# A hybrid decoder layer: the second norm's output made feature-major by transposing DMAs

### What is the reference?

```python
x1 = x + rmsnorm(einsum('bld,de->ble', m, w_out), g_post_mix)     # D = 2048
h2 = rmsnorm(x1, g_pre_ffn)
up = einsum('bld,df->blf', h2, w_up)                              # 2 x 5632 columns
c  = causal_dwconv(concat([conv_buf, up]), conv_w, conv_b)
val, gate = c[..., :D_FF], c[..., D_FF:]
f  = einsum('blf,fd->bld', gelu(gate) * val, w_down)
y  = x1 + rmsnorm(f, g_post_ffn)
```

### What does the change do?

The norm weight of the second norm comes as a third row of `gvec`, broadcast to all partitions (`GF`), and VectorE multiplies it and the reciprocal onto `x1` in one instruction that writes `bb`; ScalarE's scaling is gone. SyncE then issues one transposing DMA for each of tiles 1 to 9, from `bb` to `h2T`, on the queue that also stores `x1` and loads `x`. The context tile of two rows is still transposed by TensorE. A row of `h2T` has 1168 columns instead of 1154, and the first 14 are skipped, so that tiles 1 to 9 begin at multiples of 32 bytes. Up-projection units wait for the DMAs of their tiles; the unit list no longer has the transposes of tile 9 in it. In the order of SyncE's program, the loads of `scT` follow the last transposing DMA.

```diff
-UNITS = [(0, 0), (0, 1), (1, 0), (1, 1), (2, 0), "h2", (2, 1), (0, 2), (1, 2), (2, 2)]
+UNITS = [(0, 0), (0, 1), (1, 0), (1, 1), (2, 0), (2, 1), (0, 2), (1, 2), (2, 2)]
...
-        h2T = V("hT", 36928, BF16, "p (k n) -> p k n", k=16)
+        h2T = V("hT", 37376, BF16, "p (k n) -> p k n", k=16)[:, :, 14:1168]
...
# tensor_program: transpose_h2(t) becomes transpose_ctx(), for tile 0 alone
-                if t > 0:
-                    transpose_h2(t - 1)
+                if t == 1:
+                    transpose_ctx()
...
-                w.wait_ge(v_h2, (3, 6, 9)[c])
+                w.wait_ge(v_h2, "ctx")
+                for t in range(3 * c + 1, 3 * c + 4):
+                    w.wait_ge(d_h2[t], "all")
...
# scalar_program
-                if t >= 2:
-                    w.wait_ge(p_h2, t - 2)
+                if t == 2:
+                    w.wait_ge(p_h2, "ctx")
+                if t > 2:
+                    w.wait_ge(d_h2[t - 2], "all")
...
-                w.wait_ge(v_b, ("rs2", t))
-                w.wait_own(a_b)
-                e.activation(out=bb[t % 2][0:nr, :], in_=bx[t % 2][0:nr, :], func=AF.Copy,
-                             scale=stat[0:nr, 43 + 4 * t:44 + 4 * t]).then_inc(a_b.h, a_b.up(("xb", t)))
...
# vector_program: evict_h2(t) becomes evict_ctx(), for tile 0 alone
-                e.tensor_tensor(out=h2T[:, :, c0:c1], in0=PSb(pb, 2).rearrange("p (k n) -> p k n", k=16)[:, :, 0:nr],
-                                in1=bc(gT[:, 1, :], 1, nr), op=ALU.mult).then_inc(v_h2.h, v_h2.up(t))
...
-                    v_b.h, v_b.up(("rs2", t)))
+                    v_b.h, v_b.up())
+                w.wait_own(v_b)
+                w.wait_ge(d_gf, "all")
+                e.scalar_tensor_tensor(out=bb[t % 2][0:nr, :], in0=bx[t % 2][0:nr, :], scalar=stat[0:nr, c + 3:c + 4],
+                                       in1=GF[0:nr, :], op0=ALU.mult, op1=ALU.mult).then_inc(
+                    v_b.h, v_b.up(("xb", t)))
...
# sync_program
-                    w.wait_ge(a_b, ("xb", t - 2))
+                    w.wait_ge(v_b, ("xb", t - 2))
...
+            e.dma_start(out=GF, in_=gvec[2].partition_broadcast(128)).then_inc(d_gf.h, d_gf.up("all", 16))
             for t in range(10):
                 if t > 0:
                     w.wait_ge(v_b, ("x1", t))
                     e.dma_start(out=x1d[t - 1], in_=bx[t % 2]).then_inc(d_x1[t % 2].h, d_x1[t % 2].up(t, 16))
+                    w.wait_ge(v_b, ("xb", t))
+                    c0, c1 = cols_of(t)
+                    e.dma_start_transpose(out=h2T[:, :, c0:c1], in_=bb[t % 2]).then_inc(
+                        d_h2[t].h, d_h2[t].up("all", 16))
                 if t + 2 < 10:
                     load_bx(t + 2)
...
-    gvec = np.stack([A_(g_post_mix), A_(g_post_ffn)], axis=0)
+    gvec = np.stack([A_(g_post_mix), A_(g_post_ffn), A_(g_pre_ffn)], axis=0)
```

More of the change, by code:

```diff
@@ L188, in build_program @@
     wdn_in = din("wdn", [4, 11, 128, 2048])
-    gvec = din("gvec", [2, D])
+    gvec = din("gvec", [3, D])
     tab_in = din("tab", [128, 520])
@@ L235, in build_program @@
         place(A["st"], B_W, ("sret", 4 * NF), ("sr", 4 * NF), ("sa", 4 * NF))
-        place(B_MISC, B_W, ("bx0", 8192), ("bx1", 8192), ("yg", 8192), ("bb0", 4096), ("bb1", 4096), ("GB", 8192))
+        place(B_MISC, B_W, ("bx0", 8192), ("bx1", 8192), ("yg", 8192), ("bb0", 4096), ("bb1", 4096), ("GB", 8192), ("GF", 8192))
         place(B_W - 16384, B_W, ("UT", 16384))
@@ L288, in build_program @@
         d_wo = [S("d_wo%d" % i) for i in range(16)]
+        d_h2 = [S("d_h2%d" % i) for i in range(10)]
+        d_gf = S("d_gf")
         d_bx = [S("d_bx%d" % i) for i in range(2)]
@@ L301, in build_program @@
                   d_np, d_sc0, d_sc, d_nc, d_misc, d_gb] + d_x + d_ht + d_wk[0] + d_wk[1] + d_qk + d_v + d_g + d_mask + d_st + d_sto
-                 + d_wo + d_bx + d_x1 + d_ut + d_up + d_dn + d_fg + d_fx + d_dx + d_y)
+                 + d_wo + d_h2 + [d_gf] + d_bx + d_x1 + d_ut + d_up + d_dn + d_fg + d_fx + d_dx + d_y)
         hT = V("hT", 40960, BF16, "p (k n) -> p k n", k=16)
@@ L364, in build_program @@
         GB = V("GB", 8192)
+        GF = V("GF", 8192)
         UT = [V("UT", 8192, BF16, "p (k n) -> p k n", boff=8192 * i, k=16) for i in range(2)]
@@ L621, in tensor_program, with transpose_ctx @@
                         release((2 * bank, 2 * bank + 1), (v_m, ("a", hp, fc, c)))
[L623 to L628, removed]
+            def transpose_ctx():
+                w.wait_ge(v_b, ("xb", CTX))
+                claim(0, 1, 2, 3)
+                pv = PSb(0, 2)
                 for kc in range(16):
[L630 to L633, removed]
+                    ins = e.transpose(out=pv[:, kc * 128:kc * 128 + 2], in_=bb[0][0:2, kc * 128:(kc + 1) * 128],
+                                      identity=identb[0:2, 0:2])
+                ins.then_inc(p_h2.h, p_h2.up("ctx"))
+                release((0, 1, 2, 3), (v_h2, "ctx"))
             for t in range(10):
@@ L649, in tensor_program @@
                 release(range(2 * base, 2 * base + 8), (v_b, ("yg", t)))
-                if t > 0:
-                    transpose_h2(t - 1)
+                if t == 1:
+                    transpose_ctx()
             k = 0
             for item in UNITS:
-                if item == "h2":
-                    transpose_h2(9)
-                    continue
                 un, c = item
@@ L1111, in vector_program, with evict_ctx @@
                             v_m.h, v_m.up(("m", hp, n)))
[L1113 to L1117, removed]
-                e.tensor_tensor(out=h2T[:, :, c0:c1], in0=PSb(pb, 2).rearrange("p (k n) -> p k n", k=16)[:, :, 0:nr],
-                                in1=bc(gT[:, 1, :], 1, nr), op=ALU.mult).then_inc(v_h2.h, v_h2.up(t))
+            def evict_ctx():
+                w.wait_ge(p_h2, "ctx")
+                e.tensor_copy(out=h2T[:, :, 0:2], in_=PSb(0, 2).rearrange("p (k n) -> p k n", k=16)[:, :, 0:2]).then_inc(
+                    v_h2.h, v_h2.up("ctx"))
             w.wait_own(v_m)
@@ L1130, in vector_program @@
                 c = 40 + 4 * t
-                if t > 0:
-                    evict_h2(t - 1)
+                if t == 1:
+                    evict_ctx()
                 w.wait_ge(a_b, ("ss", t))
@@ L1184, in act @@
                                 op=ALU.mult).then_inc(v_cv.h, v_cv.up(("act", j)))
-            evict_h2(9)
             w.wait_own(v_b)
```

### Where does the old version spend its time?

One profiled execution on the slowest core, in us unless ns is written; L12 is line 12 of the kernel. 1 busy time (PEld: TensorE's weight loads), 2 busy tenths in 40 slices (PEclk: granted clock), 3 DMA queues, 4 the chain that ended last, 5 costly groups with the idle time before them and its releaser, 6 DMA issues.

```text
span 2215.0 us, 34022 instructions; the slowest of 8 cores (2205.6 to 2215.0 us)
## 1 busy us (share of the span) xinstructions
PE 2137.0 (96%) x12816; PEld 1205.8 (54%) x12816; DVE 930.4 (42%) x1702; ACT 820.0 (37%) x1632; POOL 106.1 (5%) x204
## 2 busy tenths in 40 slices
PE   4999999999999999999999999999999999999995
PEld 2456565556565656564445555555555555444442
DVE  4755533543364336432545455555455452000023
ACT  3354521542255125413445555555555552100010
POOL 1000010001000000100000000000000001101000
PEclk9999999999999999999999999999999999999998
DMA  9846282437434644566345343333334346917459
GB/s 181 188 128 144 73 149 50 125 82 129 80 114 86 102 84 124 90 108 142 140 137 113 58 77 60 74 65 70 70 64 75 60 76 129 168 45 133 86 181 303
DMA packets 82652, 241.78 MB, mean 109 GB/s; under 512 B 7598, under 2 KB 45610, under 8 KB 68650
## 3 DMA queue, kind: packets, MB, share of 16 engines
q0 software_dynamic: 28800, 133.95, 35.5%
q1 hardware_dynamic: 51100, 96.22, 13.5%
q10 hardware_dynamic: 2592, 9.44, 1.2%
HBM read 327.63 MB, written 46.35 MB: 169 GB/s over the span
## 4 chain that ended last, share of the span: by engine, by line
PE 89%; DMA 5%; DVE 3%; ACT 1%; issue 1%; DVEq 0%; POOL 0%; ACTq 0%; SPq 0%; POOLq 0%
PE ps L668 31%; PE ps L603 17%; PE ps L684 13%; PE ps L646 6%; PE ps L475 6%; PE ps L466 5%; PE ps L484 3%; DMA arena<-x1d 1%; PE ps L449 1%; DMA arena<-wk 1%; DMA y_main<-arena 1%; PE ps L427 1%; DMA arena<-xall 1%; PE ps L617 1%; PE ps L494 1%
## 5 line engine op out<-in xcount | busy, mean ns | idle before, releaser
L668 PE MATMUL ps<-arena 128*128 128x384 bf16 (+1 forms) x4224 | 689.4, 325 | 2.5 <-DVE arena L1118 2.5
L668 PEld LDWEIGHTS ps<-arena 128*128 128x128 bf16 x4224 | 409.4, 97 | 282.0 <-issue 4.5
L603 PE MATMUL ps<-arena 128*128 128x384 bf16 (+1 forms) x2304 | 380.3, 326 | 0.0
L684 PE MATMUL ps<-arena 128*128 128x512 bf16 x1584 | 342.2, 379 | 0.4 <-DVE arena L1206 0.4
L603 PEld LDWEIGHTS ps<-arena 128*128 128x128 bf16 x2304 | 224.5, 98 | 147.1
L684 PEld LDWEIGHTS ps<-arena 128*128 128x128 bf16 x1584 | 154.9, 98 | 187.4 <-issue 0.8
L1160 DVE SCALAR_TENSOR_TENSOR arena<-arena 128x1184 f32<-128x1184 f32 x88 | 127.7, 1452 | 263.4 <-ACT arena L878 260.3
L805 ACT ACTIVATE arena<-ps 128x386 f32<-128x386 f32 x144 | 70.0, 492 | 270.0 <-PE ps L603 231.2
L475 PE MATMUL ps<-arena 128*128 128x512 bf16 x640 | 149.2, 379 | 0.0
L466 PE MATMUL ps<-arena 128*128 128x512 bf16 x640 | 144.7, 379 | 0.0
L646 PE MATMUL ps<-arena 128*128 128x512 bf16 (+1 forms) x640 | 139.7, 379 | 0.8 <-DVE arena L1104 0.8
(11 more groups left out here) (145 smaller groups left out, 2015.6 us busy)
## 6 DMA issues: line engine op xcount, KB each, us to landing
arena<-wup POOLq DMA_DIRECT2D x44, 1024.0 KB, 7.9
arena<-wg POOLq DMA_DIRECT2D x48, 512.0 KB, 10.8
arena<-wdn POOLq DMA_DIRECT2D x44, 512.0 KB, 8.7
arena<-xall SPq DMA_DIRECT2D x17, 1024.0 KB, 8.8
arena<-sr SPq DMA_DIRECT2D x64, 256.0 KB, 3.4
nr_s<-arena SPq DMA_DIRECT2D x64, 256.0 KB, 2.2
x1d<-arena SPq DMA_DIRECT2D x9, 1024.0 KB, 4.3
arena<-x1d SPq DMA_DIRECT2D x9, 1024.0 KB, 12.2
```

What stands on the lines that cost most here:

```text
L603: ins = e.matmul(ps[:, bank * 512:bank * 512 + c1 - c0], lhsT=G[i % 6][:, kc, :], rhs=hT[:, kc, 126 + c0:126 + c1], start=(kc == 0), stop= ...
L668: ins = e.matmul(ps[:, bank * 512:bank * 512 + c1 - c0], lhsT=wb[:, kc, hf * 128:(hf + 1) * 128], rhs=h2T[:, kc, c0:c1], start=(kc == 0), ...
L684: ins = e.matmul(PSf(bank), lhsT=actT[:, kc, 128 * t:128 * t + 128], rhs=DS[down_slot(pc)][:, kc % 4, :], start=(kc == 0), stop=(kc == NJ ...
```

### How long did it take before?

| what | value |
|---|---|
| time, median of 3 runs (lowest to highest) | 2402.27 us (2214.66 to 2588.3) |
| profiled execution, its own time | 2216.86 us |
| its span on the slowest core (all cores) | 2215.0 us (2205.6 to 2215.0) |
| granted TensorE clock, mean, each core | 0.994 to 0.997 |
| TensorE busy | 2137.0 us, 96% of the span |
| VectorE busy | 930.4 us, 42% |
| ScalarE busy | 820.0 us, 37% |
| HBM read / written | 327.63 MB / 46.35 MB |

### What was predicted before the run?

TensorE was taken as the limit in the output projection and first up-projections; 2216.9 - 10.6 (transposes and gap) + 4 (stall for tile 9's DMA) = about 2210 us, range 2200 to 2262.

### What happened to the run time?

New time over old: 1.0035, so close to no change.

| | kernel before | changed kernel |
|---|---|---|
| time, median (lowest to highest) of 9 runs each | 2214.35 us (2211.72 to 2588.3) | 2221.79 us (2219.55 to 2624.53) |
| ratio to before, 95% interval | | 1.0035 [1.0025, 1.0046] |
| span of the slowest core | 2215.0 us | 2220.2 us |

The changed kernel is 0.35% slower, some 8 us (0.0035 x 2214 = 7.8), where 10.6 us were to be gained and 4 lost.

The account below looks back on a forecast made before the run.

Parts of the forecast that it names:

- The removed work: In the output projection, nine tiles' transposes (8.0 us) and a 2.55 us gap leave TensorE: 10.6 us gained.
- The transposing DMA beside the loads: Tile 9's transposing DMA, running beside the up-projection loads, takes 8 us, a TensorE stall of about 4.
- The room: Before the first up-projection unit needing tile 9: h2 ready at T+13.3, needed at T+17.5, leaving 4.2 us for the DMA.
- The other side: Nine tiles' small-piece transposing DMAs queue at 30 us each, about 2350 us; slower by over 2% given 0.24.

### Why the prediction missed

The forecast was a small gain, 2210 us against 2216.9 of the profiled execution; the kernel became 0.35% slower, 2221.8 us against 2214.4.

**The main cause.** The transposing DMA of the last tile is starved, that is, gets little of the DMA engines' time, by the three up-projection weight loads that start at the end of the output projection, some 12 us ahead of it, and are still running. It took 16.1 us to land where the other eight took about 4.3, and TensorE stood idle for 13.1 us (10.7 to 13.4 over the cores). With those loads held back until it had landed, it took 4.3 us, the idle time fell to 1.2 to 1.3 us, and the kernel went from 0.35% slower than before to 0.32% faster (2209.4 us). With two of the three loads left beside it, the DMA took 9.9 us and the idle time was 4.8 to 6.9 us. With the x1 store that stands ahead of it in its own queue moved behind, it still took 13.3 us, and the idle time was 7.8 to 10.6 us, 1 to 3 us less.

**The removed work: right.** Nine tiles' transposes of 0.89 us and a gap of 2.55 us were to go, 10.6 us; eight of them and the gap, 9.7 us, stood in the output projection. With the loads held back and the norm weight's broadcast loaded earlier the stage took 138.8 instead of 148.7 us, 9.9 less, and the kernel 2206.0 us. TensorE did set the pace there, and VectorE's pass of 2.35 us in place of its eviction cost that stage nothing.

**The transposing DMA beside the loads: the step that failed.** The prediction saw that the last DMA would run beside the weight loads, took the 4.3 us of a store of twice the bytes as a start, and put the DMA at 8 us, a stall of 4. The DMA took 16.1 us and the stall was 13.1. The estimate went by bytes; the trace shows packets. A transposing DMA of half a megabyte has some 2,080 packets of about 256 B, and beside loads whose packets are about 8 KB it passed one of its own for one of theirs: 47 small against 48 large in 3 us, then 1423 in the 3 us in which the loads ran out. So it had to wait until the loads were nearly done. That the engines take turns by packet is read from those counts and was not tried by itself with other packet sizes. The Trainium skill says, in "DMA: Bandwidth & Descriptors", section "Queues, rings and completion order", that each DMA engine goes round the queues it has work for packet by packet. The counts of this trace agree with it, if what the profile counts as a packet is what the page means by one, which no run here shows.

**The room: a little too large.** Six units at 2.92 us were to give 17.5 us until tile 9 is needed, and the DMA was to start at 13.3. Six units took 15.8 us, since the core read in the trace of before had a stretch of lower clock there, 0.51 for 2.9 us right behind the gap of 2.55 us (five units took 14.6 us on it, 13.2 on core 0), and the DMA started at 12.6. So 3.2 us of room instead of 4.2, less than the 4.3 us of an undisturbed DMA: 1.2 to 1.3 us of idle time stay even with the loads held back.

**Two terms that were not in the sum.** The clock: after the long idle time TensorE was granted half its clock for 5.7 us, 2.9 us lost. And the broadcast of the second norm's weight over 128 partitions, 24.7 us to landing in a queue behind two other megabyte loads and beside two weight loads: the context tile, first in the order, needs it, and TensorE lost 2.7 us of waiting and 1.7 us of lower clock. Loaded one place earlier, with the weight loads held back too, it made no wait on any core. On core 4 the terms add up: 10.6 us gained, 13.1 + 2.9 + 2.7 + 1.7 lost, 9.8 us more in all; output and up-projection together grew from 837.5 to 846.9 us there, by 9.4.

**The other side: wrong mechanism.** The slower case was a DMA of 30 us for every tile, 2350 us in all. The pieces were indeed small, some 256 B, but the eight DMAs without those three loads beside them landed in about 4.3 us and kept up.

### What carries over to other kernels?

Moving transposes off a saturated TensorE pays what they occupied there (0.89 us a tile here), as long as the last tile's longer way is covered by work that doesn't need it; count that room at the clock of the stage. Before a transfer made of many small packets is put on the path, look for what another queue starts beside it, and hold back large loads that are not needed yet: here one wait was worth some 13 us (13.0 us in the two stages; 0.67%, about 15 us, between the two ratios). An idle time of TensorE can cost more than its length, since the clock behind it was lower for some microseconds after the long ones, though not after each short one.

### What did the runs show of the hardware?

- A transposing DMA of 512 KB (128 x 2048 in bf16) within SBUF landed 4.3 us after its issue with no weight loads beside it; the x1 store of 1024 KB took 3.9 us. The Trainium skill says in "Advanced Engine Details and Errata", section "X-Bar Transpose (TRN2)", that transposing DMAs are as fast as regular ones. By bytes to landing it was less than half as fast here (119 against 263 KB per us), so the measurement decides, with the start-up time in both. Without the start-up it is about half: the slices of the trace in which it alone moves data show some 200 to 235 GB/s, and the store alone moved 1.05 MB in about 2.5 us, some 420.
- Beside the weight loads a DMA of SyncE's queue also started late: the x1 store issued at 1164.07 us had passed one packet by 1169, where the store of the tile before, issued at 1150.25, began at 1151.0.
- Issuing a transposing DMA takes SyncE's queue about 2 us, against 0.33 us for the store, and 12.2 us when the engines are taken by another queue; what stands behind it in the program waits that long, here the loads of the convolution's state (issued from 1181.5 us on, after the DMA's issue at 1169.2).
- TensorE was granted 0.50 of its clock for 5.7 us after 13.1 us of idle time, and 0.66 over the 5 us after 2.7 us of it. It fell on all eight cores after the 10.7 to 13.4 us of the changed kernel and the 4.8 to 6.9 us with two loads, and stayed at 1.00 on all after 1.2 to 1.3 us. In between it differed: behind the gap of 2.55 us in the kernel before, five units took 14.6 to 14.9 us on four cores and 13.2 us on the other four.
